# Reordering the beginning of a hybrid DeltaNet and attention layer: separate load signals, split squares, interleaved transposes

## What was changed

The five loads of rows that are transposed get a signal of their own (`rows_in`), the small ones keep `small_in`, and the beta/gate weights get `wba_in` and are issued last. The sums of squares of token tiles 1 and 3 go to DVE. DVE scales the input before it computes rotary angles; angles, gains and the sines are done during head 0's A units. The 64 transposes go four k tiles ahead of head 0's A units, in banks 4 to 7, with the splits between the weight splits. The `ba` projection stands after the A units; its transposes, the beta chain, the cumulative sum and the gates are stages 0 to 3 of head 0's D units.

```diff
-A_STAGES = {1: ["cum", "d_tokens", "a_sq"], 3: ["d_khat"], ...
-D_STAGES = {0: ["u4", "a_norm"], 1: ["q5", "a_sum"], 2: ["u5", "a_krot"], 3: ["d_wt", "conv0"],
+A_STAGES = {1: ["d_tokens", "a_sq"], 3: ["d_khat"], ...
+D_STAGES = {0: ["ba", "u4", "a_norm"], 1: ["beta", "q5", "a_sum"], 2: ["cum", "u5", "a_krot"], 3: ["d_wt", "conv0", "gates"],
...
+ROWS, SMALL = 5, 5
+AHEAD_IN = 4
+TRIG_END = KT - AHEAD_IN
...
 (TensorE)
-            pe.wait_ge(small_in, 16 * SMALL)
+            pe.wait_ge(rows_in, 16 * ROWS)
...
+            def turn_in(k):
+                if k == 0:
+                    pe.wait_ge(cols_made, 3)
+                    pe.wait_ge(scaled, TT_N)
+                if k >= 4:
+                    pe.wait_ge(in_lo_made, k - 3)
+                for t in range(TT_N):
+                    o = turn(bank[4 + k % 4][:, t * P:(t + 1) * P], tok[:, t, k * P:(k + 1) * P])
+                o.then_inc(turned, 1)
...
+                if first:
+                    for k in range(AHEAD_IN):
+                        turn_in(k)
                 for k in range(A_UNITS):
+                    if first:
+                        pe.wait_ge(in_lo_made, k + 1)
                     pe.wait_ge(lo_made, u0 + k + 1)
...
+                    if first and k + AHEAD_IN < KT:
+                        turn_in(k + AHEAD_IN)
+                if first:
+                    pe.wait_ge(ba_split, 2)
+                    for k in range(KT):
+                        for n, (a, b) in enumerate(((in_hi, wba_hi), (in_lo, wba_hi), (in_hi, wba_lo))):
+                            o = pe.matmul(m4[0:16, :], b[:, k * 16:(k + 1) * 16], a[:, k, :],
+                                          start=(k == 0 and n == 0), stop=(k == KT - 1 and n == 2))
+                    o.then_inc(ba_ps, 1)
...
 (ScalarE)
             act.dma_start(K[:, :], cst).then_inc(consts_in, 16)
-            act.dma_start(wba.rearrange("p (k n) -> p k n", k=KT), win[:, :, 4 * GW:A0]).then_inc(small_in, 16)
...
             act.dma_start(posi[:, :], positions[0].rearrange("(t p) -> p t", p=P),
                           allow_slow_non_contiguous=True).then_inc(small_in, 16)
+            act.dma_start(wba.rearrange("p (k n) -> p k n", k=KT), win[:, :, 4 * GW:A0]).then_inc(wba_in, 16)
-            for t in range(TT_N):
+            for t in (0, 2):
                 act.wait_ge(x_in[t], 16)
                 act.activation(in_lo[:, 4 * t:4 * t + 4, :], ..., ACT.Square, accum_out=stat[:, t:t + 1])
...
                 for c in range(H_UNITS):
                     ahead(hi_part, act, u0, c, last)
+                    if first and c + AHEAD_IN < KT:
+                        split_in(c + AHEAD_IN)
+                    if first and c == TRIG_END:
+                        trig()
...
 (VectorE)
+            for t in (1, 3):
+                dve.wait_ge(x_in[t], 16)
+                dve.tensor_tensor_reduce(in_lo[:, 4 * t:4 * t + 4, :], ..., ALU.mult, ALU.add, stat[:, t:t + 1]).then_inc(sumsq_v, 1)
+            dve.wait_ge(rows_ps, 1)
... (columns, then the four scalings, then three weight splits)
                 for c in range(H_UNITS):
                     ahead(lo_part, dve, u0, c, last)
+                    if first and c + AHEAD_IN < KT:
+                        split_in(c + AHEAD_IN)
+                    if first and c == TRIG_END - 8:
+                        angles()
+                    if first and c == TRIG_END - 5:
+                        reduced()
+                    if first and c == TRIG_END - 2:
+                        shifted()
+                    if first and c == TRIG_END:
+                        gains()
```

More of the change, by code:

```diff
@@ L59 @@
 BETA, GC, EG, BEG, EKD, DEC, G_ = range(7)
-A_STAGES = {1: ["cum", "d_tokens", "a_sq"], 3: ["d_khat"], 4: ["d_kk"], 5: ["a_tail"], 6: ["d_ti"], 7: ["q0"],
+A_STAGES = {1: ["d_tokens", "a_sq"], 3: ["d_khat"], 4: ["d_kk"], 5: ["a_tail"], 6: ["d_ti"], 7: ["q0"],
             8: ["u0"], 9: ["q1"], 10: ["u1"], 11: ["q2"], 12: ["u2"], 13: ["q3"], 14: ["u3"], 15: ["q4", "a_evac"]}
-D_STAGES = {0: ["u4", "a_norm"], 1: ["q5", "a_sum"], 2: ["u5", "a_krot"], 3: ["d_wt", "conv0"],
+D_STAGES = {0: ["ba", "u4", "a_norm"], 1: ["beta", "q5", "a_sum"], 2: ["cum", "u5", "a_krot"], 3: ["d_wt", "conv0", "gates"],
             4: ["v0", "a_turn", "tanh0"], 5: ["r0", "a_score0", "fin0"], 6: ["v1", "a_mask0"],
@@ L82 @@
 assert EPILOGUE.count(UNIT_STEP) == EARLY
-SMALL = 11
+ROWS, SMALL = 5, 5
+AHEAD_IN = 4
+TRIG_END = KT - AHEAD_IN
 DVE_SIN, DVE_DB, DVE_ABS, DVE_G, DVE_EXPS, DVE_BEG = 17, 18, 21, 24, 27, 28
@@ L237, in hybrid_layer @@
         conv_tap = lambda tap, c: pcol[:, tap * 24 + c:tap * 24 + c + 1]
+        rows_in = sem("rows_in")
         small_in = sem("small_in")
+        wba_in = sem("wba_in")
         x_in = [sem(f"x_in{t}") for t in range(TT_N)]
@@ L250, in hybrid_layer @@
         sumsq = sem("sumsq")
+        sumsq_v = sem("sumsq_v")
         rstd = sem("rstd")
@@ L261, in hybrid_layer @@
         cum_ps = sem("cum_ps")
-        gates_ready = sem("gates_ready")
         tanh_done = sem("tanh_done")
@@ L529, in stages, with ba @@
             def stages(h, d, first):
+                def ba():
+                    pe.wait_ge(ba_rows, 1)
+                    for t in range(TT_N):
+                        o = pe.transpose(m5[:, t * 16:(t + 1) * 16], zs[0:16, t * P:(t + 1) * P], ident[0:16, 0:16])
+                    o.then_inc(ba_ps, 1)
                 def cum():
@@ L652, in stages @@
                 if first:
-                    st["cum"] = cum
+                    st["ba"], st["cum"] = ba, cum
                 for i in range(NL):
@@ L764, in _ @@
                                (prow2[KT:KT + 1], delta_out_norm_w), (prow2[KT + 1:KT + 2], attn_out_norm_w)):
-                act.dma_start(dst_, src_).then_inc(small_in, 16)
+                act.dma_start(dst_, src_).then_inc(rows_in, 16)
             act.dma_start(K[:, :], cst).then_inc(consts_in, 16)
-            act.dma_start(wba.rearrange("p (k n) -> p k n", k=KT), win[:, :, 4 * GW:A0]).then_inc(small_in, 16)
             for dst_, src_ in ((wqk[:, 0, :], q_norm_w), (wqk[:, 1, :], k_norm_w), (hb[:, 0:HEADS], a_log),
@@ L777, in _, with split_in, trig @@
                                accum_out=stat[:, t:t + 1]).then_inc(sumsq, 1)
[L778 to L787, removed]
             for u in range(AHEAD):
                 hi_part(act, 0, u, A_N)
[L790 to L800, removed]
+            act.wait_ge(cols_made, 3)
+            def split_in(k):
+                act.wait_ge(turned, k + 1)
+                act.activation(in_hi[:, k], bank[4 + k % 4][:, :], ACT.Copy,
+                               scale=pcol[:, CONV * 24 + k:CONV * 24 + k + 1]).then_inc(in_hi_made, 1)
+            def trig():
+                act.wait_ge(wba_in, 16)
+                act.activation(wba_hi[:, :], wba, ACT.Copy).then_inc(ba_split, 1)
+                act.wait_ge(dve0, DVE_SIN)
+                act.activation(cs[:, 1].rearrange("p t n -> p (t n)"), aT[:, 0:256], ACT.Sin).then_inc(act0, 1)
+                act.activation(cs[:, 0].rearrange("p t n -> p (t n)"), aT[:, 256:512], ACT.Sin).then_inc(act0, 1)
             def body(h, first, last):
@@ L804, in body @@
                 st = stages(h, h - 1, u0, first)
+                if first:
+                    for k in range(AHEAD_IN):
+                        split_in(k)
                 for c in range(H_UNITS):
                     ahead(hi_part, act, u0, c, last)
+                    if first and c + AHEAD_IN < KT:
+                        split_in(c + AHEAD_IN)
+                    if first and c == TRIG_END:
+                        trig()
                     run(st, (A_STAGES.get(c, []) if c < A_UNITS else D_STAGES.get(c - A_UNITS, [])), first)
@@ L893, in a_prob, with beta, gates @@
                     act.activation(pT[:, 0:n], m5[:, 0:n], ACT.Copy).then_inc(pT_ready, 1)
+                def beta():
+                    act.wait_ge(dve0, DVE_DB)
+                    act.activation(gt[:, 2], gt[:, 0], ACT.Tanh, scale=0.5).then_inc(act0, 1)
+                    act.wait_ge(dve0, DVE_ABS)
+                    act.activation(gt[:, 6], gt[:, 5], ACT.Exp, scale=-1.0).then_inc(act0, 1)
+                    act.wait_ge(act0, 4)
+                    act.activation(gt[:, 7], gt[:, 6], ACT.Ln, bias=1.0).then_inc(act0, 1)
+                    act.activation(ast[:, 0:HEADS], hb[:, 0:HEADS], ACT.Exp).then_inc(act0, 1)
+                def gates():
+                    act.wait_ge(dve0, DVE_EXPS)
+                    act.activation(gt[:, 13], gt[:, 10], ACT.Exp).then_inc(act0, 1)
+                    act.activation(gt[:, 14], gt[:, 12], ACT.Exp).then_inc(act0, 1)
+                    act.activation(gt[:, 15], gt[:, 11], ACT.Exp).then_inc(act0, 1)
                 st = dict(d_tokens=d_tokens, a_sq=a_sq, d_khat=d_khat, d_ti=d_ti, d_wt=d_wt, d_norm=d_norm,
                           a_evac=a_evac, a_turn=a_turn)
+                if first:
+                    st["beta"], st["gates"] = beta, gates
```

(116 more changed lines are left out.)

## The computation

```python
h = rms_norm(x, attn_norm_w[l])
proj = h @ w_in[l].astype(h.dtype)
qkv_raw, dz, db, da, aq, ak, av = jnp.split(
    proj, [3 * DELTA_WIDTH] + list(SPLIT_POINTS[3:]), axis=-1)
...
beta = jax.nn.sigmoid(db.astype(jnp.float32))
g = -jnp.exp(a_log[l].astype(jnp.float32)) * jax.nn.softplus(
    da.astype(jnp.float32) + dt_bias[l].astype(jnp.float32))
...
aq = rope(rms_norm(aq.reshape(bsz, seq, N_ATTN_HEADS, HEAD_DIM), q_norm_w[l]), positions)
```

## Where the time went without the edit

| what | value |
|---|---|
| time, median of 3 runs | 2704.82 us (2704.6 to 2706.18) |
| span of the profiled execution | 2701.7 us |
| PE busy | 2574.5 us (95%) |
| DVE busy | 1125.6 us (42%) |
| ACT busy | 828.9 us (31%) |
| POOL busy | 255.3 us (9%) |
| PE busy from 0 to 61 us | 22.02 us |

### Profiler output for the unedited kernel

The page is one execution under the profiler, slowest core; times in us unless marked ns, Lnnn a source line. Parts: engine busy times, 40 slices in busy tenths (PEclk is TensorE's granted clock), DMA queues, the critical chain, the costliest instruction groups (busy, mean ns, idle before and its releaser), DMA issues.

```text
span 2701.7 us, 36699 instructions
## 1 busy us (share of the span) xinstructions
PE 2574.5 (95%) x12602; PEld 2188.6 (81%) x12602; DVE 1125.6 (42%) x1769; ACT 828.9 (31%) x1497; POOL 255.3 (9%) x235
## 2 busy tenths in 40 slices
PE   4999999999999988898999999999999999999999
PEld 2888979888898877786888888888888888888887
DVE  3546465565646564223333333333333333333333
ACT  3322232323223231224433223432233432222221
POOL 0122223212122320002000000000000000000000
PEclk9999999999999998999999999999999999999999
DMA  3322222222222221432333333333333333333334
GB/s 106 89 65 60 67 56 60 63 66 61 58 66 57 61 66 36 146 96 58 98 97 97 97 94 95 97 97 97 94 91 99 97 97 96 90 99 97 96 97 128
DMA packets 346196, 228.73 MB, mean 85 GB/s; under 512 B 16930, under 2 KB 312228, under 8 KB 344996
## 3 DMA queue, kind: packets, MB, share of 16 engines
q1 hardware_dynamic: 342080, 222.35, 29.8%
q10 hardware_dynamic: 4068, 5.75, 0.6%
HBM read 223.85 MB, written 4.19 MB: 84 GB/s over the span
## 4 chain that ended last, share of the span: by engine, by line
PE 63%; DVE 2%; POOL 1%; DMA 1%; issue 0%; ACT 0%; ACTq 0%; POOLq 0%; DVEq 0%
PE bank L485 61%; PE bank L446 1%; POOL h2c L1373 1%; DMA big<-in_x 1%; DVE big L1270 0%; PE bank L442 0%; DVE wlo L373 0%; ACT gs L938 0%; DVE y L1156 0%; DVE in_lo L1210 0%; PE bank L593 0%; PE bank L603 0%; ACT whi L368 0%; PE bank L602 0%; DVE Q L1092 0%
## 5 line engine op out<-in xcount | busy, mean ns | idle before, releaser
L373 DVE TENSOR_TENSOR wlo<-raw,whi 128x512 fp32r<-128x512 f32 (+1 forms) x848 | 597.6, 709 | 1082.1 <-ACT whi L368 1069.9
L368 ACT ACTIVATE whi<-raw 128x512 fp32r<-128x512 f32 (+1 forms) x848 | 514.8, 613 | 1198.2 <-PE bank L485 1197.7
L485 PE MATMUL bank<-in_hi,whi 128*128 128x512 f32 x1920 | 768.2, 400 | 5.9 <-DVE big L1270 3.8
L485 PE MATMUL bank<-in_hi,wlo 128*128 128x512 f32 x1920 | 751.1, 391 | 0.0
L485 PE MATMUL bank<-in_lo,whi 128*128 128x512 f32 x1920 | 751.0, 391 | 0.0
L485 PEld LDWEIGHTS bank<-in_hi,whi 128*128 128x128 f32 x1920 | 363.1, 189 | 82.4 <-issue 9.3
L485 PEld LDWEIGHTS bank<-in_hi,wlo 128*128 128x128 f32 x1920 | 362.3, 189 | 77.6
L485 PEld LDWEIGHTS bank<-in_lo,whi 128*128 128x128 f32 x1920 | 363.2, 189 | 75.1 <-issue 1.9
L485 PE MATMUL bank<-whi,in_hi 128*128 128x384 f32 (+1 forms) x768 | 285.7, 372 | 11.6 <-DVE wlo L373 9.4
L485 PE MATMUL bank<-wlo,act_hi 128*128 128x512 f32 x704 | 277.4, 394 | 0.0
L485 PE MATMUL bank<-whi,in_lo 128*128 128x384 f32 (+1 forms) x768 | 276.6, 360 | 0.0
(11 more groups left out here) (224 smaller groups left out, 1823.6 us busy)
## 6 DMA issues: line engine op xcount, KB each, us to landing
raw<-in_w_gate_up SPq DMA_DIRECT2D x352, 256.0 KB, 2.9
raw<-in_w_down SPq DMA_DIRECT2D x176, 256.0 KB, 3.1
raw<-in_w_in SPq DMA_DIRECT2D x128, 256.0 KB, 2.8
raw<-in_w_in SPq DMA_DIRECT2D x128, 192.0 KB, 2.7
raw<-in_w_out SPq DMA_DIRECT2D x64, 256.0 KB, 3.1
big<-in_x SPq DMA_DIRECT2D x4, 1024.0 KB, 10.9
big<-in_x ACTq DMA_DIRECT2D x4, 1024.0 KB, 10.1
out<-big SPq DMA_DIRECT2D x16, 256.0 KB, 3.8
```

The lines of the kernel that those rows point to most:

```text
L368: e.activation(whi[c % RING][:, 0:n], raw[c % RING][:, 0:n], ACT.Copy).then_inc(hi_made, 1)
L373: e.tensor_tensor(wlo[c % RING][:, 0:n], raw[c % RING][:, 0:n], whi[c % RING][:, 0:n], ALU.subtract).then_inc(lo_made, 1)
L485: o = pe.matmul(dst_, a, b, start=(start and n == 0), stop=(stop and n == 2))
```

## Forecast, written ahead of the run

TensorE was taken to bound the kernel nearly everywhere (95% busy) except its first 61 us. The terms 8+2+3+2-3 gave 12 us saved; leaning to slightly more, the forecast was 2692 us, range 2685 to 2699.

## Timing with the edit

Change in run time: -0.55%.

The changed kernel took 2689.72 us (median of 4 runs, 2688.37 to 2690.8), the kernel before 2705.5 us (4 runs beside it, 2704.6 to 2706.27). The ratio is 0.9945, with a 95% interval from 0.9931 to 0.996: 15.8 us faster. The two profiled executions differ by 12.7 us only (spans 2701.7 and 2689.0).

The account below looks back on a forecast made before the run.

Parts of the forecast that it names:

- early start: Before head 0: scaling from near 21 us to near 26 instead of starting at 29.42, about 8 us saved.
- an ACT that leaves its transfer queue earlier: Kernel's start: ACT may still be held about 11.6 us at its queue, so nothing more was taken there.
- near 21: Kernel's start: scaling begins near 21 us with angles moved, squares shared and no wait for small loads.
- Weaving the transposes into the first products: Head 0's front: only about 2.5 us of lead-in stays exposed, 12 further tiles cost 6.4 us; 2 us saved.
- 3 us around it: Beta/gate product and its tail, 47.36 to 61.33 us: slow first matmuls and the turn-around go, about 3 us saved.
- 2 us of idle time in the A units: Head 0's A units: their own 2.4 us of TensorE idle time should shrink by about 2.
- 3 us at the rotation: Head 0's D units: beta chain and gates stand on DVE ahead of the key rotation, costing 3 us more.
- 2 us net (3+2-3): Beta/gate move: 3 us around the product plus 2 of A-unit idle time, minus 3 charged at the rotation.
- Sharing the squares between two engines: Kernel's start: squares shared by two engines help scaling start near 21 us, within the 8 us; no separate size.

Follow-up runs that it names:

- the second form of the later chain: Changed kernel with the beta chain at stage 5 of head 0's D units, cumulative sum at 8, gates at 9: 2685.09 us, ratio 0.9944 to the kernel before.

## Afterwards

### Why the prediction was right

The forecast was 2692 us (2685 to 2699), and 2689.72 us was measured. **The main cause of the 15.8 us is that the transposes of the normalised input begin at 25.40 us instead of 34.44: before it scales x, VectorE no longer computes the 17 rotary-angle operations, nor waits for ACT's split of the beta/gate weights.** With the angles alone put back before the scalings, the transposes came at 32.39 us and the kernel took 2695.91 us (on another chip: 0.9977 of the kernel before beside it, where the change has 0.9945). With the early start kept and both the woven transposes and the later beta/gate product taken back, ACT's copies of head 1's q, k, v (head 1's mark) stood at 195.15 us, for 206.56 before the change and 192.78 with all of it: the early start brings 11.4 of 13.8 us. Not all of the 11.4 is earned: 9.0 are there at the transposes, and 1.5 came only between the D units and that mark, where the kernel before ran four matmuls slowly behind its wait of 2.34 us, and the kernel with both taken back, behind the same wait, none.

- The early start was forecast at 8 us and measured 9.0, with nothing taken for an ACT that leaves its transfer queue earlier. The number fits, but this step of the reasoning doesn't. ACT was freed: the long issue is now that of the beta/gate weights (4.88 us for 11.59), and its first square stands at 12.18 us for 19.41. That mattered, as the kernel before shows:

```profile
18.12 1.28 ACT L776 ACT_TABLE_LOAD   x1 [18.12 <-issue]
...
21.87 0.57 POOL L1295 TENSOR_TENSOR stat<-stat,mhalf 128x1 f32<-128x1 f32 x1
...
27.00 0.40 ACT L779 ACTIVATE wba_hi<-y 128x256 fp32r<-128x256 f32 x1
...
29.09 0.42 DVE L1018 TENSOR_TENSOR wba_lo<-y,wba_hi 128x256 fp32r<-128x256 f32 x1
```

  With ACT held until 18.12, the first 1/rms was ready at 22.44 us, so scaling could not have begun near 21. By that row (an estimate) the early start would have been about 7 us, and the other 2 of the 9.0 are the load order's. Besides, the forecast names only the angles, but VectorE's split of the beta/gate weights stood ahead of the scalings too. It waits for ACT's split of them, which ended at 27.40 behind all four squares, under a microsecond before the angles ended (28.26). The change moved that split away as well. Moving the angles alone would have brought the scalings to about 27.9 us (an estimate from these rows), only 1.5 us earlier: the angles cost 7.0 us when put back, but alone they would have bought little. No run moved the angles, the split or the load order alone.
- Weaving the transposes into the first products was forecast at 2 us. With them all in front again, head 1's mark came 1.7 us later. The reasoning holds: VectorE's 16 splits (11.15 us) set the pace in front, and the transposes themselves still cost TensorE their time when woven (from the first product to the beta/gate product 39.71 us for 33.38, so 0.53 us for each of 12 k tiles, as forecast).
- The move of the beta/gate product, and of the beta chain (the small operations of VectorE and ACT that turn its result into beta and gate), was forecast to free 3 us around it and 2 us of idle time in the A units, and to cost 3 us at the rotation. Both sides were undersized, and their errors nearly cancelled, which is luck. From the start of the transposes to that of the D units, the kernel gained 11.1 us (65.25 down to 54.13) where 7 were forecast for weaving and move together. About 7.6 of the 11.1 are waits of TensorE that are gone (4.41, 0.77, 0.44 and 1.93 us). Before, the beta chain stood ahead of the weight splits of units 3 and on; TensorE ran dry until 70.97 us for 1.93, and the matmuls behind that took 0.52 us for 0.33. That second cost, the slow clock after a wait, was in no term of the sum but the 3 us around the product. It is partly chance: with the chain put back ahead of head 0, TensorE ran dry for 1.72 us at the same place and no matmul behind it was slow.
- The price was charged at 3 us and was 6.4: from the start of the D units to head 1's mark the kernel before took 106.9 us and the changed one 113.25. The wait itself grew by 3.5 us (2.34 to 5.83), close to the charge. About 1 us is small matmuls that used to stand ahead of the D units, and the rest is for the most part slow matmuls: eight for four behind this wait, and six behind one of 2.44 us at 153.8, where the kernel before had none behind the same wait. VectorE's in-order timeline from 68 to 95 us shows why the wait grew:

```profile
83.89 0.18 DVE L1226 COPY kbg<-bank 128x32 f32<-128x32 f32 x1
...
88.17 0.19 DVE L1233 SCALAR_TENSOR_TENSOR kbg<-kbg 128x32 f32<-128x32 f32 x1 [3.17 <-ACT ast L914]
88.40 0.19 DVE L1234 SCALAR_TENSOR_TENSOR kbg<-kbg,ast 128x32 f32<-128x32 f32 x1
88.62 1.22 DVE L1167 TENSOR_REDUCE ast<-aT 128x8 f32<-128x1024 f32 x1
```

  GpSimd had the squares of q and k at 71.1 us, but VectorE sums them only at 88.62, behind the product and behind a chain in which it waits 3.17 us for ACT. ACT's own rows there hold three table loads of 1.28 us each. The Trainium skill's page "ScalarE activation tables: per-element evaluation and per-set limits", section "What a function is on this engine", gives 1283 ns for one, and the trace agrees. Both rotations follow the sum, and TensorE waits 5.8 us for them where it had waited 2.3. With the chain moved behind the rotation that wait was 1.8 us, so the chain's place is shown to be its cause. But 4.7 us appeared at the cumulative sum (the kernel took 2688.13 us), or 3.0 us at the first softmax turn when the sum was put later still (2685.09 us).
- With the early start kept and the product back in its old place (transposes in front in both), the D units began 8.8 us later (2.7 of them a wait that the edit itself brought), yet head 1's mark moved by only 0.7 us; the kernel took 2689.42 us. So this part of the change, forecast at 2 us net (3+2-3), pays nothing that can be told from scatter by head 1, and perhaps less than nothing, since 2.7 us of the other kernel's delay were the edit's own.
- Sharing the squares between two engines, which I had taken as a help, is a cost: with all four on the ACT that is now free early the transposes began 1.7 us earlier.

### What to carry to other kernels

Look first at what stands in front of the one operation that frees the bottleneck engine; a chain that is needed only much later (here the angles, 6.5 us) is the cheapest thing to move. But look for a second one that ends nearly as late (here the split of the beta/gate weights, waiting for ACT): as long as it stays, moving the first brings little, 1.5 us here by estimate. When a chain is moved off one path, find in each engine's in-order timeline what it now stands ahead of: here it went from the weight splits to the rotation, and the wait followed it. Judge a front-end change of some us by marks in the trace, such as the first product of head 1, since the total time mixes in what the clock does later.

### What the runs showed of the hardware that was not expected

**The clock after a short wait.** After TensorE's wait of 5.83 us the granted clock fell to about half, 1.2 GHz of 2.4, and 128x512 matmuls took 0.63 us for 0.40. Busy time of the engines in the changed kernel, during the wait and after it (the last numbers but two are the granted clock):

```profile
94.80:100.60 5.80, 0.03 (x1) 0.00 (x0) 5.66 (x5) 0.00 (x0) 5.49 (x5) 0.85 0.00 0
100.60:106.00 5.40, 5.34 (x18) 4.58 (x19) 4.52 (x11) 1.13 (x5) 0.00 (x1) 0.53 0.17 49
```

Whether a shorter wait does this can't be told beforehand. In the traces of all eight kernels, from the beta/gate product to the turn of head 1's keys (150 to 168 us), so many matmuls took 0.5 us or more behind a wait of TensorE (most others take 0.33 us with 384 columns and 0.40 with 512):

| wait, us | where | slow matmuls behind it |
|---|---|---|
| 5.8 | turn of q and k, four kernels | 6, 7, 8, 9 |
| 4.7 | cumulative sum, one kernel | 11 |
| 4.4 | beta/gate product, the kernel before | 8 |
| 3.0 and 2.7 | first softmax turn; beta/gate product | 5 and 8 |
| 2.4 to 2.5 | head 1's keys, all eight kernels | none in five; 6, 9 and 9 in three |
| 2.3 | turn of q and k, two kernels | 4 and none |
| 1.7 to 1.9 | weight splits, two kernels | 10 and none |
| 1.8 | turn of q and k, two kernels | none |

So the same wait at the same place can cost nothing or up to about 1.5 us more. Where the slow stretch came, it cost 0.8 to 2.3 us beyond the wait (an estimate: 0.15 or 0.2 us for each slow matmul, from their starts 0.32 for 0.17 or 0.43 for 0.23 us apart). The number of slow matmuls does not follow the length of the wait either: ten behind 1.93 us, eight behind 5.83.

**Transposes and the clock.** In the kernel with all transposes in front, the first product after 10.9 us of nearly unbroken f32 transposes took 0.42 us and the next ones 0.34, full speed. After only 3.3 us of them the next products took 0.52 us in the changed kernel, but 0.34 in the second form of the later chain, whose front is the same:

```profile
28.48 0.42 PE L467 MATMUL bank<-whi,in_hi 128*128 128x384 f32 x1
28.74 0.34 PE L467 MATMUL bank<-wlo,in_hi 128*128 128x384 f32 x1
```

So the number of transposes before it does not decide it alone. The Trainium skill's page "TensorE: Matmul & The Clock Gate", section "Part 4: PE-mode transpose", says that full clock doesn't engage for transpose-mode work; in these two traces, that of the 10.9 us and that of the rows above, the products right behind this kernel's transposes (`pe.transpose`) ran at full speed at once, which does not fit it. The recorded clock reads 1.00 in both the fast and the slow stretch, so for the first 30 us of a trace the durations are the better witness.

**Where the scatter of the total time sits.** Executions of the kernel before lay between 2695.11 and 2706.06 us on the first of the two chips of the experiments, with mean granted clocks of 0.987 and 0.981. One part of it can be seen. From head 7's mark to the long unbroken stretch of the output projection, the changed kernel took 182.7 us, as did the kernel before, and the one with all transposes in front 175.8 us, for the same work. Busy time in the last part of that stretch, of the changed kernel and then of the other:

```profile
1040.00:1090.00 50.00, 37.53 (x151) 30.65 (x151) 12.86 (x24) 10.37 (x27) 2.26 (x3) 0.75 0.31 111
```

```profile
1040.00:1085.00 45.00, 34.30 (x152) 27.79 (x153) 12.80 (x24) 10.89 (x28) 2.26 (x3) 0.84 0.34 123
```

Nearly the same matmuls (151 and 152) got a clock of 0.75 in one and 0.84 in the other. TensorE stands idle for a quarter of that window (37.53 us busy of 50). It seems that which of its waits lower the clock varies from one execution to the next, as in the table above; that is not shown for this stretch. No part of the change touches this stretch. Whether an earlier arrival can favour a better clock there was not tried.
